# Expert up weights in two transfers of 4 MB instead of four of 2 MB

## What was changed

The up weights of an expert come in two transfers of 4 MB. A partition now holds four neighbouring rows of the matrix, 32 KB in one piece. The slots are laid out anew so that the two slots of one transfer lie side by side. A transfer waits until both of its slots are used, and the products wait for the whole 4 MB. For experts 0 and 1 halves of 2 MB are kept for a part of the loads. The contraction rows have another order, so the transposes, the router's weights and the modulation columns follow it, and the normalized rows are stored in the order in which the gathers read them, so that the gather's columns are neighbours. The next stage's loads wait for one more count of the down products, since a down slot lies elsewhere.

```diff
-            for k in range(AHEAD):
-                up_load(sp, M, A, 0, k)
+            up_load(sp, M, A, 0, 0)
...
+HOMES = (("shared", 0), ("shared", 1), ("expert_ring", 0), ("expert_ring", 1), ("shared", 2), ("expert_ring", 2))
 def expert_slot(M, n):
-    ring, at = (M["shared"], n) if n < AHEAD else (M["expert_ring"], n - AHEAD)
-    return ring[:, WIDE_SLOT * at:WIDE_SLOT * (at + 1)]
+    ring, at = HOMES[n]
+    return M[ring][:, WIDE_SLOT * at:WIDE_SLOT * (at + 1)]
...
-def up_load(sp, M, A, e, k):
-    src = A["w_mlp1"][0, bass.ds(e, 1), 2 * P * k:2 * P * (k + 1), :].rearrange("o (p k) n -> p (o k n)", k=2)
-    sp.dma_start(expert_slot(M, k), src).then_inc(M["up_here"][k], 16)
+def up_load(sp, M, A, e, a):
+    ring, at = HOMES[2 * a]
+    src = A["w_mlp1"][0, bass.ds(e, 1), 4 * P * a:4 * P * (a + 1), :].rearrange("o (p k) n -> p (o k n)", k=4)
+    sp.dma_start(M[ring][:, WIDE_SLOT * at:WIDE_SLOT * (at + 2)], src).then_inc(M["up_here"][a], 16)
+def up_load_half(sp, M, A, e, k):
+    a = k // 2
+    src = A["w_mlp1"][0, bass.ds(e, 1), 4 * P * a:4 * P * (a + 1), :].rearrange("o (p k) n -> p (o k) n", k=4)
+    sp.dma_start(expert_slot(M, k).rearrange("p (k n) -> p k n", k=2), src[:, 2 * (k % 2):2 * (k % 2) + 2, :]).then_inc(M["up_here"][a], 16)
...
-            def up_load_freed(i, e, k, free_first):
-                if free_first:
-                    sp.wait_ge(up_used, (i - 1) * UP + k + 1)
-                up_load(sp, M, A, e, k)
+            def up_load_freed(i, e, a):
+                sp.wait_ge(up_used, (i - 1) * UP + 2 * a + 2)
+                up_load(sp, M, A, e, a)
...
             def first_slots_early():
+                down_load(0, 0, 0, False, False)
...
-                for k in range(AHEAD, UP):
-                    up_load(sp, M, A, 0, k)
+                up_load_half(sp, M, A, 0, 2)
                 sp.wait_ge(mixed["full"], mixed["products"])
-                for k in range(DOWN):
-                    down_load(0, 0, k, False, False)
+                up_load_half(sp, M, A, 0, 3)
+                down_load(0, 0, 1, False, False)
...
-                nc.scalar.activation(hn[:, t, :], x_sb[:, t, :], ACT.Identity, scale=rstd[:, t:t + 1]).then_inc(h_ready, 1)
+                by_column = hn[:, t, :].rearrange("p (s j c) -> p s j c", s=2, j=4)
+                nc.scalar.activation(by_column, x_sb[:, t, :].rearrange("p (s c j) -> p s j c", s=2, j=4), ACT.Identity, scale=rstd[:, t:t + 1]).then_inc(h_ready, 1)
...
-                        at = 2 * P * (2 * part + k // 2) + k % 2
-                        last = nc.tensor.matmul(gathered_bank(part, first_of_all)[:, P * k:P * k + P], hn[:, t, at:at + 2 * P - 1:2], pick[:, t].rearrange("p j s -> p (j s)"), start=t == 0, stop=t == T - 1)
+                        at = N * part + P * k
+                        last = nc.tensor.matmul(gathered_bank(part, first_of_all)[:, P * k:P * k + P], hn[:, t, at:at + P], pick[:, t].rearrange("p j s -> p (j s)"), start=t == 0, stop=t == T - 1)
...
-                    if k % 2 == 0:
-                        pe.wait_ge(up_here[k // 2], (i + 1) * 16)
+                    if k % 4 == 0:
+                        pe.wait_ge(up_here[k // 4], up_landed(i, k // 4))
...
                 sp.wait_ge(summed["up_used"], E * UP)
+                sp.wait_ge(summed["down_used"], (E - 1) * DOWN)
```

More of the change, by code:

```diff
@@ L567, in mixer @@
     rows_logit = M["rows_logit"]
-    g_ffn_rows = shared[0:4, 12288:12288 + 2 * P]
+    g_ffn_rows = shared[0:2, 12288:12288 + 4 * P]
     nT = place(11264, KC, S)
@@ L762, in on_gpsimd @@
             pool.wait_ge(full, jobs.full("ao7"))
-            pool.dma_start(g_ffn_rows, A["g_ffn"][0].rearrange("(s n) -> s n", s=4)).then_inc(late_here, 16)
-            pool.dma_start(w_router.rearrange("p (s j) e -> p s (j e)", j=2), A["w_router"][0].rearrange("(s p j) e -> p s (j e)", p=P, j=2)).then_inc(late_here, 16)
+            pool.dma_start(g_ffn_rows, A["g_ffn"][0].rearrange("(s n) -> s n", s=2)).then_inc(late_here, 16)
+            pool.dma_start(w_router.rearrange("p (s j) e -> p s (j e)", j=4), A["w_router"][0].rearrange("(s p j) e -> p s (j e)", p=P, j=4)).then_inc(late_here, 16)
             pool.dma_start(b_router.unsqueeze(1), A["b_router"][0:1, :].partition_broadcast(P)).then_inc(late_here, 16)
@@ L832, in on_scalar @@
                 elif name == "gcol":
-                    last = nc.scalar.copy(g_ffn_col, b[:, 0:KC].rearrange("p (j s) -> p j s", j=2))
+                    last = nc.scalar.copy(M["columns"][:, 2 * KC:3 * KC].rearrange("p (s j) -> p j s", j=4), b[:, 0:KC].rearrange("p (j s) -> p j s", j=4))
                 elif name.startswith("mod"):
@@ L1154, in on_tensor, with quarter @@
                         pe.wait_ge(table_here, 32)
+                    def quarter(row, at, i):
+                        if g in (3, 4):
+                            return row[:, at:at + N].rearrange("p (c h j) -> p h c j", h=2, j=2)[:, i % 2]
+                        return row[:, at + D // 4 * (i % 2):at + D // 4 * (i % 2 + 1)]
                     for i in range(4):
                         out = b[32 * i:32 * i + 32, 0:D // 4]
-                        nc.tensor.matmul(out, ones[:, 0:32], ada_sums[:, D // 4 * i:D // 4 * (i + 1)], start=True, stop=False)
+                        nc.tensor.matmul(out, ones[:, 0:32], quarter(ada_sums, N * (i // 2), i), start=True, stop=False)
                     for i in range(4):
@@ L1161, in on_tensor @@
                         row = 2 * g + i // 2
-                        last = nc.tensor.matmul(out, ident[0:12, row:row + 1].to_broadcast([12, 32]), b12[:, D // 4 * (i % 2):D // 4 * (i % 2 + 1)], start=False, stop=True)
+                        last = nc.tensor.matmul(out, ident[0:12, row:row + 1].to_broadcast([12, 32]), quarter(b12, 0, i), start=False, stop=True)
                 elif name == "gcol":
                     pe.wait_ge(late_here, 48)
-                    for j in range(2):
-                        last = nc.tensor.transpose(b[:, 4 * j:4 * j + 4], g_ffn_rows[:, j::2], ident[0:4, 0:4])
+                    for j in range(4):
+                        last = nc.tensor.transpose(b[:, 2 * j:2 * j + 2], g_ffn_rows[:, j::4], ident[0:2, 0:2])
                 elif name == "fcol":
@@ L1292 @@
 UP, DOWN = 4, 2
+PAIRS_UP = UP // 2
 AHEAD = 3
+HOMES = (("shared", 0), ("shared", 1), ("expert_ring", 0), ("expert_ring", 1), ("shared", 2), ("expert_ring", 2))
 LEAST = -3.0e38
 def expert_slot(M, n):
-    ring, at = (M["shared"], n) if n < AHEAD else (M["expert_ring"], n - AHEAD)
-    return ring[:, WIDE_SLOT * at:WIDE_SLOT * (at + 1)]
+    ring, at = HOMES[n]
+    return M[ring][:, WIDE_SLOT * at:WIDE_SLOT * (at + 1)]
 def down_rows(M, odd, k):
@@ L1493, in one_round @@
                 if later:
-                    for k in range(UP):
-                        sp.wait_ge(down_used, i0 * DOWN)
-                        up_load(sp, M, A, 0, k)
+                    sp.wait_ge(down_used, i0 * DOWN)
+                    for a in range(PAIRS_UP):
+                        up_load(sp, M, A, 0, a)
                     for odd in range(2):
@@ L1501, in one_round @@
                     first_slots_early()
-                for k in range(UP):
-                    up_load_freed(i0 + 1, 1, k, True)
+                if later:
+                    for a in range(PAIRS_UP):
+                        up_load_freed(i0 + 1, 1, a)
+                else:
+                    for k in range(UP):
+                        sp.wait_ge(up_used, k + 1)
+                        up_load_half(sp, M, A, 1, k)
                 with sp.Fori(1, PAIRS - 1) as q:
@@ L1506, in one_round @@
                         e = sp.snap(q * 2 + odd)
-                        for k in range(UP):
-                            up_load_freed(i0 + e, e, k, True)
+                        for a in range(PAIRS_UP):
+                            up_load_freed(i0 + e, e, a)
                         for k in range(DOWN):
@@ L1776, in on_tensor @@
                     for k in range(4):
-                        at = 2 * P * (2 * half + k // 2) + k % 2
-                        last = nc.tensor.transpose(b[:, P * k:P * k + P], x_sb[:, t, at:at + 2 * P - 1:2], ident)
+                        at = 4 * P * half + k
+                        last = nc.tensor.transpose(b[:, P * k:P * k + P], x_sb[:, t, at:at + 4 * P - 3:4], ident)
                     last.then_inc(full, 1)
@@ L1828, in gather, with up_landed @@
                     for t in range(T):
-                        at = 2 * P * (2 * part + k // 2) + k % 2
-                        last = nc.tensor.matmul(gathered_bank(part, first_of_all)[:, P * k:P * k + P], hn[:, t, at:at + 2 * P - 1:2], pick[:, t].rearrange("p j s -> p (j s)"), start=t == 0, stop=t == T - 1)
+                        at = N * part + P * k
+                        last = nc.tensor.matmul(gathered_bank(part, first_of_all)[:, P * k:P * k + P], hn[:, t, at:at + P], pick[:, t].rearrange("p j s -> p (j s)"), start=t == 0, stop=t == T - 1)
```

(6 more changed lines are left out.)

## The program it belongs to

```python
h = modulate(rms_norm(x, g_ffn), sh_f, scale_f)   # (256, 1024)
# for each expert e, on the tokens that chose it:
up = h @ w_mlp1[e] + b_mlp1[e]      # w_mlp1[e]: (1024, 2048) f32, 8 MB
y = gated(up) @ w_mlp2[e] + b_mlp2[e]   # w_mlp2[e]: (1024, 1024) f32, 4 MB
# x += gt_f * sum over the chosen experts of gate * y
```

## Baseline

| what | before |
|---|---|
| time, median of 3 | 1874.78 us |
| the profiled execution's own time | 1875.52 us |
| its span in the trace | 1873.7 us |
| TensorE busy | 1796.4 us (96%) |
| VectorE, ScalarE busy | 773.3 us, 571.5 us |
| moved by DMA | 592.40 MB, 316 GB/s over the span |
| experts' stage, start of the first gather to the next stage's first products | 361.55 to 1281.62 us |
| TensorE busy, 1100 to 1200 us | 96.12 us |
| DMA, 1100 to 1200 us | 431 GB/s |

### Its profile

One profiled execution on the slowest core, in us unless ns is written; L12 is line 12 of the kernel. 1 busy time (PEld: TensorE's weight loads), 2 busy tenths in 40 slices (PEclk: granted clock), 3 DMA queues, 4 the chain that ended last, 5 costly groups with the idle time before them and its releaser, 6 DMA issues.

```text
span 1873.7 us, 24258 instructions
## 1 busy us (share of the span) xinstructions
PE 1796.4 (96%) x9768; PEld 1135.2 (61%) x9768; DVE 773.3 (41%) x1146; ACT 571.5 (31%) x913; POOL 16.5 (1%) x33
## 2 busy tenths in 40 slices
PE   6999999999999999989999999999999999999998
PEld 4799888733333333333333333337988888978886
DVE  3767655512112111121111111116676656676665
ACT  4444554411011110010100111105555545645552
POOL 0000001000000000000000000000000000000000
PEclk9999999999999999999999999999999999999999
DMA  9986655999999999999999999999356566336642
GB/s 359 325 262 231 239 190 197 351 425 427 431 430 430 431 430 431 429 431 429 429 431 430 431 430 430 431 428 337 129 177 201 181 201 202 126 102 206 197 169 101
DMA packets 155979, 592.40 MB, mean 316 GB/s; under 512 B 6767, under 2 KB 85807, under 8 KB 129152
## 3 DMA queue, kind: packets, MB, share of 16 engines
q1 hardware_dynamic: 153184, 582.75, 79.1%
q0 software_dynamic: 2512, 8.45, 1.5%
q10 hardware_dynamic: 208, 0.15, 0.0%
HBM read 590.26 MB, written 1.07 MB: 316 GB/s over the span
## 4 chain that ended last, share of the span: by engine, by line
PE 81%; DMA 12%; DVE 4%; ACT 2%; issue 1%; SPq 0%; ACTq 0%; DVEq 0%
PE psum L1849 20%; DMA expert_ring<-in_w_mlp_dram 9%; PE psum L1869 9%; PE psum L452 9%; PE psum L392 7%; PE psum L394 7%; PE psum L393 7%; PE psum L451 4%; PE psum L1831 3%; PE psum L436 2%; PE psum L437 2%; PE psum L438 2%; PE psum L1889 2%; DMA slots_ahead<-in_a_w_in_dram 1%; PE psum L1838 1%
## 5 line engine op out<-in xcount | busy, mean ns | idle before, releaser
L1849 PE MATMUL psum<-shared,expert_arena 128*64 128x512 f32 x1536 | 340.2, 595 | 8.8 <-DMA shared<-in_w_mlp_dram 8.8
L452 PE MATMUL psum<-layer_x_parts,layer_w_hi 128*128 128x512 f32 x704 | 240.5, 396 | 0.4 <-DVE layer_x_parts L2216 0.4
L1849 PEld LDWEIGHTS psum<-shared,expert_arena 128*64 128x64 f32 x1536 | 106.2, 137 | 220.9 <-issue 202.6
L1675 DVE TENSOR_SCALAR expert_arena<-psum 128x512 f32<-128x512 f32 x32 | 22.1, 692 | 527.7 <-PE psum L1849 527.7
L1570 ACT ACTIVATE expert_arena<-expert_arena 128x512 f32<-128x512 f32 x32 | 20.1, 629 | 501.3 <-DVE expert_arena L1675 501.3
L451 PE MATMUL psum<-layer_x_parts,layer_w_lo 128*128 128x256 f32 x616 | 171.8, 279 | 0.0
L353 DVE TENSOR_TENSOR mixer_w_lo<-mixer_ring,mixer_w_hi 128x1024 fp32r<-128x1024 f32 x96 | 116.2, 1223 | 87.7 <-ACT mixer_w_hi L348 87.2
L353 DVE TENSOR_TENSOR layer_w_lo<-slots_ahead,layer_w_hi 128x1024 fp32r<-128x1024 f32 x96 | 116.8, 1224 | 85.5 <-ACT layer_w_hi L348 85.5
L348 ACT CAST mixer_w_hi<-mixer_ring 128x1024 fp32r<-128x1024 f32 x96 | 99.9, 1048 | 144.7 <-PE psum L394 75.8
L452 PEld LDWEIGHTS psum<-layer_x_parts,layer_w_hi 128*128 128x128 f32 x704 | 125.8, 188 | 24.6 <-DVE layer_x_parts L2216 0.8
L392 PE MATMUL psum<-layer_w_hi,layer_x_parts 128*128 128x512 f32 (+1 forms) x368 | 134.2, 365 | 1.5 <-DVE layer_x_parts L2216 1.5
(11 more groups left out here) (330 smaller groups left out, 2640.9 us busy)
## 6 DMA issues: line engine op xcount, KB each, us to landing
shared<-in_w_mlp_dram SPq DMA_DIRECT2D x97, 2048.0 KB, 19.0
expert_ring<-in_w_mlp_dram SPq DMA_DIRECT2D x63, 2048.0 KB, 22.7
mixer_ring<-in_w_in_dram SPq DMA_DIRECT2D x38, 1024.0 KB, 6.0
slots_ahead<-in_w_mlp_dram SPq DMA_DIRECT2D x15, 2048.0 KB, 24.5
mixer_ring<-in_w_ada_dram SPq DMA_DIRECT2D x22, 1024.0 KB, 5.7
slots_ahead<-in_w_ffn_in_dram SPq DMA_DIRECT2D x22, 1024.0 KB, 5.0
memory_kv<-in_w_mlp_dram SPq DMA_DIRECT2D x15, 1024.0 KB, 24.5
kept<-in_w_mlp_dram SPq DMA_DIRECT2D x15, 1024.0 KB, 26.7
```

What stands on the lines that cost most here:

```text
L452: last = self.nc.tensor.matmul(out, hi, both[:, k].rearrange("p h s -> p (h s)"), start=k == 0, stop=k == KC - 1)
L1849: last = nc.tensor.matmul(U[CAP * h:CAP * h + CAP, N * n:N * n + N], xg[:, k, j, :], expert_slot(M, k // 2)[:, at:at + N], start=False, st ...
```

## Measured

Run time went up by 0.53%.

| what | before | after |
|---|---|---|
| time, median | 1874.91 us (6 runs) | 1885.36 us (1883.82 to 1887.62, 6 runs) |
| ratio to before | | 1.0053, interval 1.0043 to 1.0063 |
| the profiled execution's own time | 1875.52 us | 1886.0 us |
| its span in the trace | 1873.7 us | 1884.0 us |
| experts' stage, first transposes of the rows | 352.34 us | 353.34 us |

The kernel became 10.4 us slower. The forecast was 1873.8 us, with a range up to 1879 us. The whole loss lies ahead of the next stage's first products, which start 10.2 us later. The entry into the experts' stage accounts for 1.0 us of that and the stage itself for 9.2 us.

What follows compares the result with a forecast made beforehand. The weight stream bounds the experts' stage; 3.7 us saved by longer packets is taken back by the coarser wait, TensorE's DMA waits of 0.31 and 0.77 us go: about -1 us, so 1873.8 us, range 1867.5 to 1879 (8 in 10).

Steps and rivals of the forecast that it cites:

- The bound: Experts' stage: the weight stream at 430 GB/s sets the pace, 29.3 us for an expert's 12.58 MB.
- cheaper gathers: Experts' stage: they bring nothing, since TensorE's work has no effect as long as transfers stay queued.
- TensorE's 27.3 us for each expert: Experts' stage: TensorE needs about 27.3 us per expert, less than the 29.3 us of its weight transfers.
- The gain per packet: Weight stream: a 32 KB packet saves 8 ns, some 60 transfers of 4 MB save 3.7 us.
- The rival that the prediction named for a slower end: Long packets save nothing, expert 30's up products end 3.65 us late, about 1878 us; slower had chance 0.19.
- the stream should not starve: Expert 31's up weights: second transfer issued at about 1236.7 us, while the first keeps the engines until 1239 us.
- The coarser landing at the end: Expert 30's last 4 MB leave 7.3 us of products, not 3.65 us, taking back the stream's 3.7 us.

Runs made afterwards that it cites:

- both waits fine: Changed kernel with 2 MB up transfers, each issued when its own slot is used, and products waiting for each 2 MB: 1873.58 us.

## Review

### Why the prediction was wrong

**The main cause.** The stream of weights, which bounds the experts' stage at 430 GB/s, ran dry three times, for 2.99, 5.65 and 2.07 us, because two waits became coarser together. A transfer now waits until 4 MB of the previous expert are used, and the products wait until 4 MB have landed. With 2 MB transfers and both waits put back, in the new layout, the kernel took 1873.58 us and had no gap. With the same 2 MB transfers and both waits left coarse (at 4 MB) it took 1886.20 us, the changed kernel's loss in full. With only the wait for the landing coarse it took 1879.53 us, with only the wait before the issue coarse 1878.72 us. The two waits cost it, not the long pieces, the layout or the strided reads.

**The bound was right.** The prediction had the stream bound the stage at 29.3 us for each expert, and so had cheaper gathers bring nothing. TensorE's 27.3 us for each expert, the other side of that comparison, hold for the first experts only: before the change the first transfers for experts 2 and 4 were issued at 389.32 and 443.85 us, those for experts 18 and 30 at 856.75 and 1194.46 us, or 28.1 us for each, without any wait of TensorE for weights in between. So in the second half of the stage TensorE regains little more than 1 us of lost time with each expert, not 2 us. The stream's bound makes a gap permanent: nothing later moves the missed bytes faster, so each microsecond of an empty queue comes back at the end.

**The gain per packet was about right.** Predicted were 8 ns saved on each 32 KB, from the rate of shorter packets in another stage, with 414 GB/s taken out of slices between 129 and 431 GB/s, and so in part by luck. Two packets of 16 KB took 2 x 611 ns and one of 32 KB 1213 ns, so it was 9 ns. Between 410 and 830 us the stream moved 181.13 MB against 180.49 MB, 0.35% more, about 3.1 us over the 870 us of streaming, where 3.7 us were predicted (60 transfers with eight packets of 8 ns are 3.8 us). By the landings of expert 3's and expert 16's last up weights it was 1.6 us of 380 us, or 3.6 us over 870 us. The kernels with 2 MB transfers in the new layout had 0.4 of these 1.6 us as well, so the long pieces themselves are worth about 2.7 us. Little of it reached the end. Against the same waits with 2 MB transfers the stage took 938.5 us instead of 938.6 us in the profiled executions, and the gaps grew from 8.5 to 10.7 us in sum: where TensorE's products set the next issue, a faster stream only empties its queue sooner. The rival that the prediction named for a slower end, long packets that save nothing, is therefore not what happened.

**The step that failed: "the stream should not starve".** It was checked at one place, the second transfer of expert 31, which was to be issued at 1236.7 us while the first kept the engines until 1239 us. In fact the first transfer itself was issued at 1238.57 us, when only one of the 16 DMA engines still had a packet, and the second at 1247.33 us. The queue without a pause in the trace before was read as a reserve. It was not measured how close to empty it came, and that decides what a wait of 3.5 us more may cost. Before the change the first transfer for expert 2 was issued 2.6 us before the last bytes ahead of it landed (389.32 and 391.95 us), that for expert 18 5.7 us before (856.75 and 862.48 us) and that for expert 31 8.5 us before (1224.33 and 1232.84 us). After it, the first was issued 0.7 us too late (393.56 and 392.85 us), the second 2.7 us too late (866.40 and 863.68 us), and the third had 1.6 us left (1238.57 and 1240.16 us), too little to keep all engines fed. The third place lost 6.9 us by the two waits together; with 2 MB transfers and only one of them coarse, 5.0 us (the landing) or 4.0 us (the issue) were left there. Two places were not looked at:

- At the start TensorE is not waiting for weights, so its products alone set the issue. The first transfer for expert 2 was issued at 389.32 us before and 393.56 us after. With 2 MB transfers, each issued when its own slot was used, and products that waited for 4 MB, it was issued at 389.47 us and the gap was gone. With both transfers issued only when both slots were used, and products that waited for 2 MB, the gap was 2.90 us. So it belongs to the wait before the issue.
- At the change of TensorE's two loops TensorE is idle for 4.7 us (5.0 us before) and then runs down products ahead of up products. It went on at 842.96 us before and at 848.62 us after. With 2 MB transfers and both waits at 4 MB it went on at 847.59 us, so the two waits account for most of the delay; about 1 us may come from a drop of its clock in this one execution (below). The first transfer for expert 18 went out at 866.40 us instead of 856.75 us. Here both waits count: with 2 MB transfers the gap was 2.68 us with only the wait for the landing coarse, a mere thinning with only the wait before the issue coarse, and 4.61 us with both.

**The coarser landing at the end was sized about right.** The prediction gave it 3.65 us, less some slack. After the last up weights, 7.09 us of products stand instead of 3.65 us; waits of 0.77 us and about 0.5 us behind them went away, and 1.8 us remained. The prediction placed this loss behind expert 30's weights; as the stream was late by then, it counted behind expert 31's. What it did not see is that the same wait also delays the next issue.

**The sum, from the two traces.** The last up weights' products start 8.4 us later: 1.0 us from the entry and 10.7 us from the gaps, less 3.1 to 3.6 us of faster streaming, which makes 8.1 to 8.6 us. The 8.4 us and the 1.8 us behind them give the 10.2 us by which the next stage starts later. The 1.0 us of the entry was also not foreseen; with both waits coarse and 2 MB transfers the stage began at 352.42 us, as it had before the change (352.34 us).

### What to carry to other kernels

A queue that never pauses in the trace says that it has work, not how much is left; before a transfer is made larger, compare the time at which each transfer is issued with the time at which the queue in front of it ends, above all where the compute engine is not waiting for data (the start, a change of loops, the last rounds). Doubling a transfer in a ring with one set of buffers makes the loop longer twice, by the wait for the landing and by the wait for the release, and both count against the same reserve: before expert 31 it shrank from 8.5 to 1.6 us. A saving per packet of less than 1% is worth it only where neither wait grows with the transfer.

### What the runs showed of the hardware

A small transfer of another queue took longer beside the long packets. The router's bias, 16 KB issued by GpSimd, landed 10.1 us after its issue before and 13.1 us after, while the first 4 MB transfer was under way; TensorE then waited 0.5 us for it, and the stage began 1.0 us later; of the rest, transposes of the row `g_ffn` took 0.2 us more and 0.2 us come from ahead of them. With 16 KB pieces and everything else as coarse as in the changed kernel it landed in 9.2 us and the stage began at 352.42 us, as before. Before the change, from 310 to 330 us:

```profile
kept<-in_b_router_dram POOLq DMA_DIRECT2D x1, 16.0 KB, 10.1
```

After it:

```profile
kept<-in_b_router_dram POOLq DMA_DIRECT2D x1, 16.0 KB, 13.1
```

The Trainium skill says that each DMA engine takes turns between its queues at the granularity of whole packets (DMA: Bandwidth & Descriptors, Queues, rings and completion order). The trace fits that, with a packet of 1213 ns ahead of each small one instead of 611 ns, but the runs don't single it out as the cause.

TensorE's granted clock does not explain the loss. The changed kernel's profile has six drops of 3.4 us to half clock (1.2 GHz of 2.4) between 500 and 800 us, where the kernel before had none. Each begins within 1.4 us after TensorE had waited about 2 us for weights, and behind all but the last TensorE waited for weights again. Behind the last, at 795.62 us, where 32 products took 8.78 us instead of 7.09 us, it did not wait for them again before the change of the loops, so up to 1.7 us of the second gap in that one execution may come from it. With both waits coarse and 2 MB transfers there was no such drop at 795 us and the gap was still 4.61 us. At the change of the loops itself, within the 4.5 to 5.0 us in which TensorE is idle, the clock fell to half in every kernel, before the change too: for 6.83 us in all but the one with both waits fine, which had 3.41 us. Two runs of the changed kernel, however, took 1886.0 us each, one at a mean clock of 0.992 and the other at 0.997.

What stays open is why the kernel with both waits fine moved 180.87 MB from 410 to 830 us against 180.49 MB before, with pieces of the same length. Most of it lies at one place: from the landing of expert 2's last up weights to that of expert 3's passed 30.63 us before, and 29.2 to 29.5 us in all five kernels with the new layout. The time of the kernel with both waits fine is not clearly different from before.
